# Last layer norm of a decoder step: three last passes move to ScalarE and GpSimd, three row additions from TensorE to GpSimd

**Trace summary.** How to read it: one execution, slowest core, us unless ns; L and a number is a source line. 1 busy time by engine, 2 the same in 40 slices (tenths; PEclk the granted TensorE clock), 3 DMA queues, 4 the chain that set the end, 5 groups by cost and what they waited for, 6 DMA issues and landing times.

```text
span 890.1 us, 12851 instructions
## 1 busy us (share of the span) xinstructions
PE 809.1 (91%) x5380; PEld 626.5 (70%) x5380; DVE 394.5 (44%) x716; ACT 272.0 (31%) x520; POOL 73.5 (8%) x96
## 2 busy tenths in 40 slices
PE   2899999998999999999999989988999888697885
PEld 1889999887887788999999978877533333232331
DVE  5646652986456549232323275657122211111228
ACT  6558012555144465222222250120212212111122
POOL 2200300000001100000000010002011110100000
PEclk9999999999899999999999999998999989988998
DMA  9331647213234331322232263169999999999974
GB/s 308 115 121 63 201 130 261 54 48 108 54 100 137 109 124 50 95 72 95 71 96 71 90 252 120 29 258 414 361 420 420 419 420 421 420 420 418 414 309 150
DMA packets 68362, 183.36 MB, mean 206 GB/s; under 512 B 7491, under 2 KB 42531, under 8 KB 57264
## 3 DMA queue, kind: packets, MB, share of 16 engines
q1 hardware_dynamic: 56848, 149.18, 44.8%
q0 software_dynamic: 10768, 30.93, 9.7%
q10 hardware_dynamic: 688, 2.43, 0.8%
HBM read 170.36 MB, written 25.56 MB: 220 GB/s over the span
## 4 chain that ended last, share of the span: by engine, by line
PE 68%; SPq 10%; DVE 9%; DMA 7%; ACT 4%; issue 2%; POOL 0%; DVEq 0%; POOLq 0%; ACTq 0%
PE bank L1788 16%; PE bank L1789 15%; PE bank L1790 15%; SPq L624 7%; PE bank L2193 7%; DMA wgu<-in_w_exp_up 3%; SPq L628 3%; PE bank L2217 3%; DMA ring<-in_w_out 1%; PE bank L2013 1%; PE bank L2024 1%; DMA ring<-in_w_q 1%; DMA Xg<-h_rows,idx 1%; PE bank L2031 1%; PE bank L2040 1%
## 5 line engine op out<-in xcount | busy, mean ns | idle before, releaser
L1788 PE MATMUL bank<-hT,ring 128*128 128x288 f32 (+4 forms) x608 | 182.8, 301 | 9.6 <-POOL osb L712 7.0
L1790 PE MATMUL bank<-hT,ring 128*128 128x288 f32 (+4 forms) x608 | 181.0, 298 | 0.0
L2193 PE MATMUL bank<-wgu,XT 128*64 128x512 f32 x512 | 123.8, 639 | 27.0 <-DMA wgu<-in_w_exp_up 23.5
L1788 PEld LDWEIGHTS bank<-hT,ring 128*128 128x128 f32 (+1 forms) x608 | 114.3, 188 | 14.0 <-issue 10.4
L2193 PEld LDWEIGHTS bank<-wgu,XT 128*64 128x64 f32 x512 | 42.7, 147 | 104.5 <-issue 101.3
L1790 PEld LDWEIGHTS bank<-hT,ring 128*128 128x128 f32 (+1 forms) x608 | 114.5, 188 | 0.6
L1220 DVE TENSOR_TENSOR ring<-ring,ring 128x2048 fp32r<-128x2048 f32 (+2 forms) x32 | 66.9, 2091 | 98.3 <-ACT ring L878 98.2
L878 ACT ACTIVATE ring<-ring 128x2048 fp32r<-128x2048 f32 (+2 forms) x32 | 55.1, 1724 | 108.6 <-PE bank L1790 108.6
L1709 DVE TENSOR_TENSOR act<-bank,sil 128x256 f32<-128x256 f32 x16 | 6.8, 425 | 145.4 <-PE bank L2203 122.3
L1789 PE MATMUL bank<-hlo_r,ring 128*128 128x288 f32 x240 | 70.7, 295 | 0.0
L1789 PE MATMUL bank<-osb,ring 128*128 128x296 f32 (+4 forms) x224 | 67.9, 303 | 0.0
(11 more groups left out here) (365 smaller groups left out, 1468.8 us busy)
## 6 DMA issues: line engine op xcount, KB each, us to landing
wd<-in_w_exp_down SPq DMA_DIRECT2D x32, 1024.0 KB, 26.3
wgu<-in_w_exp_gate SPq DMA_DIRECT2D x26, 1024.0 KB, 26.4
wgu<-in_w_exp_up SPq DMA_DIRECT2D x26, 1024.0 KB, 28.2
ring<-in_w_in SPq DMA_DIRECT2D x17, 1024.0 KB, 5.2
wgu<-in_w_exp_gate SPq DMA_DIRECT2D x12, 512.0 KB, 17.0
wgu<-in_w_exp_up SPq DMA_DIRECT2D x12, 512.0 KB, 18.0
expert_rows<-in_zero SPq DMA_DIRECT2D x9, 512.0 KB, 10.3
ring<-in_w_in SPq DMA_DIRECT2D x8, 512.0 KB, 5.3
```

The costliest lines, as they stand in the source:

```text
L1788: pe.matmul(out, sh, mh, start=first, stop=False)
L1790: return pe.matmul(out, sl, mh, start=False, stop=last)
L2193: ins = pe.matmul(bk[t, :].rearrange("p (h f) -> p h f", h=2), XT[:, kc, t], wgu[n][a][:, :, kc, :], start=(kc == 0), stop=(kc == KC - 1))
```

**Old kernel.**

| | us |
|---|---|
| median of 3 runs | 896.82 (893.03 to 897.83) |
| profiled execution, its own time | 891.93 |
| span of the profiled execution | 890.1 |
| VectorE busy, 865 to 872 / 872 to 880 / 880 to 887 | 6.30 / 7.79 / 6.62 |
| TensorE busy in the same three | 7.00 / 7.75 / 0.00 |
| ScalarE busy in the same three | 3.08 / 2.96 / 1.65 |
| GpSimd busy in the same three | 0.00 / 0.00 / 0.00 |

**Computes.**

```python
def layer_norm(x, g, b):
    mu = jnp.mean(x, -1, keepdims=True)
    var = jnp.mean(jnp.square(x - mu), -1, keepdims=True)
    return (x - mu) * lax.rsqrt(var + EPS) * g + b

ff = hier_moe(hp, ...)          # two experts for each row, weighted and added
hp = layer_norm(DN_ALPHA * hp + ff, ln2_g, ln2_b)
```

**Modification.** GpSimd adds the second plane to the first in place for tiles 2 to 4, and VectorE waits for it (planes_added); TensorE leaves the identity matmuls of those tiles out. For tiles 0 to 2 VectorE only makes the reciprocal; ScalarE then writes y1 / std into y0 and GpSimd adds b. Tiles 3 and 4 keep their last pass on VectorE and have a semaphore of their own for the store.

```diff
+POOL_ADDS = 2
+POOL_ENDS = 3
@@ SyncE, stores
             for i in range(TILES):
-                sp.wait_ge(y_ready, i + 1)
+                if i < POOL_ENDS:
+                    sp.wait_ge(y_ready, i + 1)
+                else:
+                    sp.wait_ge(last_ready, i - POOL_ENDS + 1)
                 dst = O[0][0, i * P:i * P + P, :] if i < 4 else O[1].rearrange("b t d -> (b t) d")
                 sp.dma_start(dst, y0[0:ROWS[i], i, :]).then_inc(y_out, 16)
@@ GpSimd, after the loop
             pool.sem_inc(loop_done, 1)
+            for i in range(POOL_ADDS, TILES):
+                rows = y0[0:ROWS[i], i, :]
+                pool.wait_ge(y_back[i], 32)
+                pool.tensor_tensor(rows, rows, y1[0:ROWS[i], i, :], ALU.add).then_inc(planes_added, 1)
+            for i in range(POOL_ENDS):
+                pool.wait_ge(ln_in, 96)
+                pool.wait_ge(y_scaled, i + 1)
+                pool.tensor_tensor(y0[:, i, :], y0[:, i, :], lnb, ALU.add).then_inc(y_ready, 1)
@@ ScalarE, for tile i
                 act.activation(rstd[0:r, i:i + 1], mv[0:r, i, 1:2], ACT.Sqrt, scale=1.0 / D, bias=epsc[0:r, 0:1])\
                    .then_inc(y_sq, 1)
+                j = i - 1
+                if 0 <= j < POOL_ENDS:
+                    act.wait_ge(inverse_ready, j + 1)
+                    act.activation(y0[:, j, :], y1[:, j, :], ACT.Copy, scale=rstd[:, 5 + j:6 + j]).then_inc(y_scaled, 1)
@@ VectorE, for tile i
                     dve.wait_ge(y_back[i], 32)
+                    if i >= POOL_ADDS:
+                        dve.wait_ge(planes_added, i - POOL_ADDS + 1)
                     for x in range(2):
@@ VectorE, for tile j = i - 1
                     dve.wait_ge(y_sq, j + 1)
-                    link(dve.reciprocal(rstd[0:r, 5 + j:6 + j], rstd[0:r, j:j + 1]))
-                    dve.scalar_tensor_tensor(y0[0:r, j, :], y1[0:r, j, :], rstd[0:r, 5 + j:6 + j], lnb[0:r, :], ALU.mult,
-                                             ALU.add).then_inc(y_ready, 1)
+                    inverse = dve.reciprocal(rstd[0:r, 5 + j:6 + j], rstd[0:r, j:j + 1])
+                    if j < POOL_ENDS:
+                        inverse.then_inc(inverse_ready, 1)
+                    else:
+                        link(inverse)
+                        dve.scalar_tensor_tensor(y0[0:r, j, :], y1[0:r, j, :], rstd[0:r, 5 + j:6 + j], lnb[0:r, :], ALU.mult,
+                                                 ALU.add).then_inc(last_ready, 1)
@@ TensorE, for tile i
-                for x in range(2):
+                for x in range(2 if i < POOL_ADDS else 0):
                     pe.matmul(sum_bank(i, x)[0:r, :], ident[0:r, 0:r], y1[0:r, i, 512 * x:512 * x + 512], start=True, stop=False)
                 for x in range(2):
                     pe.matmul(sum_bank(i, x)[0:r, :], late_hot[:, i * P:i * P + r], Yt[y_place("late")[0]][:, 512 * x:512 * x + 512],
-                              start=False, stop=True).then_inc(sum_full, 1)
+                              start=(i >= POOL_ADDS), stop=True).then_inc(sum_full, 1)
```

More of the change, by code:

```diff
@@ L459, in decoder_kernel @@
         late_in, late_ready, sum_full = sem("late_in"), sem("late_ready"), sem("sum_full")
+        planes_added, inverse_ready, y_scaled, last_ready = (sem("planes_added"), sem("inverse_ready"), sem("y_scaled"),
+                                                             sem("last_ready"))
         OUTS = [0]
```

**Outcome.** About level: a run takes 0.3% more time than it did.

Over 20 runs of each, the changed kernel takes 895.89 us and the kernel before 893.38 us: a ratio of 1.003 (1.0016 to 1.0045), that is 2.7 us slower (1.4 to 4.0); the two medians differ by 2.5 us. The forecast was 2.7 us faster. Its 894.1 us stood on the first median of before, 896.82 us of three runs, 3.4 us above that of twenty; so the time itself lies near it, and the direction is the other one. The profiled execution after took 895.16 us.

A forecast was written before the change was run, and what follows sets the result against it. VectorE was taken to set the end after the expert loop: 3.6 us off it, about 1 us eaten by GpSimd, 2.7 us left, so 896.8 - 2.7 = 894.1 us, range 889.5 to 898.0.

The forecast's parts named there:

- Three last passes at 1.20 us, 3.6 us off VectorE: After the expert loop, three of five last passes leave VectorE: 3 x 1.20 = 3.6 us, VectorE ending near 883.2.
- The dropped matmuls run ahead of VectorE and free nothing: The matmuls that the change drops were said to run ahead of VectorE, so dropping them gains nothing.
- A GpSimd pass of at most 2.56 us: A 128x512 GpSimd pass takes 1.28 us, so each of six added 128x1024 passes should take at most 2.56 us.
- GpSimd done near 883.5, and the stores of tiles 3 and 4 queue behind tile 2's: GpSimd's additions done near 876, its last passes about 883.5; last store issued near 884.5; about 1 us of 3.6 eaten.
- The strongest way to the other side: GpSimd and VectorE passes reading the same tiles slow each other: 3.8 us per GpSimd pass, about 902 us; slower by over 0.5%: 0.09.

**Why the prediction was wrong.**

Forecast was a time within half a per cent of before and 2.7 us less. The first came; the second did not, the kernel got 2.7 us slower. That the measured 895.89 us still lies near the forecast 894.1 us is luck: the 896.82 us of three runs that it was reckoned from lay 3.4 us above the median of twenty.

The main cause: GpSimd's additions and VectorE's passes with two operands in SBUF don't run at the same time, they take turns. The change put six GpSimd passes beside the VectorE passes that set the end. Five VectorE passes that had taken 1.28 us took 2.13, 1.73, 1.75, 3.18 and 3.17 us, 5.56 us more together. The three passes taken off VectorE were worth 4.01 us (measured without any GpSimd pass, with the second plane of tiles 2 to 4 and b of tiles 0 to 2 left out). The balance is 1.55 us lost, and the trace has 1.54 (from the first sum to VectorE's last pass 23.30 us instead of 21.76). Six GpSimd additions put into the kernel before, on a dead buffer and with nobody waiting for them, lengthened that stretch by 6.69 us and the time by 0.76% (0.5 to 1.0), which shows that it is neither the order of the work nor the shared tiles. The other 1.10 us of the loss came after VectorE's end, with the last store.

By the Trainium skill (SBUF — State Buffer, section "SBUF: two separate sides") the pair of ports that VectorE shares with GpSimd is an exclusive lock: of a GpSimd pass and a VectorE pass with two SBUF inputs ("only against a GpSimd op that reads SBUF") the one that starts first gets it for the whole instruction, and the other blocks. The traces agree: with the last passes alone moved, a VectorE pass begun 0.17 us behind a GpSimd pass of 2.36 us took 3.28 us; beside GpSimd fills, which read nothing, it stayed at 1.28 us, beside copies it took up to 1.86; and VectorE's sums with one operand in PSUM stayed at 0.66 to 0.69 us throughout.

Point by point:

- Three last passes at 1.20 us, 3.6 us off VectorE: right, and a little small. With the three passes gone and no GpSimd pass and no identity matmul of tiles 2 to 4, the stretch fell by 4.01 us and the time to 0.9955 (0.993 to 0.9979) of before. The 1.20 us are the gap between two starts. They leave out that the last pass began 0.19 us behind the start of the reciprocal it needs, where with the last pass gone the next sum follows 0.07 us behind that start.
- The dropped matmuls run ahead of VectorE and free nothing: wrong once the three passes are off VectorE, which is what the change aims at. With the three passes off VectorE and the identity matmuls kept, VectorE waited for TensorE and the stretch fell by 1.87 us only, in place of 4.01. Once VectorE needs 2.85 us for a tile, TensorE's two sets of matmuls, some 1.72 us each, are the slower of the two.
- A GpSimd pass of at most 2.56 us: right for a pass with no VectorE pass in its way, 2.34 to 2.36 us. In the changed kernel four of the six took some 3.3 us. VectorE's passes were priced from a stretch in which GpSimd did nothing, GpSimd's from passes that had not had to wait for VectorE, and the two were put side by side as if they added nothing to each other; that is the step that failed.
- The trace of before had the sign, right beside one of the GpSimd passes that gave the price. A VectorE subtraction of 128x128 with two SBUF operands, begun 0.16 us behind it, took 1.29 us, longer than the same subtraction of 128x1024 with GpSimd idle (1.22 us), and it ended 0.16 us behind the GpSimd pass:

```profile
24.52 1.22 DVE L1220 TENSOR_TENSOR ring<-ring,ring 128x1024 fp32r<-128x1024 f32 x1
...
29.63 1.29 POOL L712 TENSOR_TENSOR osb<-osb,hT 128x512 fp32r<-128x512 f32 x1 [8.43 <-ACT hT L895]
...
29.79 1.29 DVE L1220 TENSOR_TENSOR ring<-ring,ring 128x128 fp32r<-128x128 f32 x1
```

- GpSimd done near 883.5, and the stores of tiles 3 and 4 queue behind tile 2's: the queue was right, the time was not. The additions were to be done near 876 and were done at 877.93: the second, which was to lie mostly ahead of 872.8, could only begin at 872.27, when its rows had landed, and the third had a VectorE pass in its way. The last passes then took 3.3 us each, GpSimd was done at 887.78, and three stores were issued within 1.6 us. The last landed 4.0 us after its issue instead of 2.9, so the tail grew by 1.10 us. With VectorE's part that is 1.54 + 1.10 = 2.64 us, against 2.7 us (1.4 to 4.0) by the ratio.
- The strongest way to the other side: the engines, reading the same tiles, slow each other; 3.8 us to a GpSimd pass, 902 us: they do slow each other, at 3.3 us instead of 3.8, but not for the same tiles, since additions on a dead buffer do it too. The price was too high: a GpSimd pass runs on beside VectorE's sums from PSUM. And it was given too little weight: slower by over half a per cent had 9%, and a smaller loss had no cause named for it.

**What to carry to other kernels.**

Before moving a pass from VectorE to GpSimd, count the VectorE passes left in the same stretch that read two operands from SBUF: each one that meets a GpSimd pass costs up to the whole of that pass (here up to 2.0 us of 2.36), while VectorE passes with an operand in PSUM and ScalarE's kept their length. In such a stretch add GpSimd's passes to VectorE's two-operand passes; only the rest of VectorE's time hides GpSimd's. The six idle additions, 14 us of work at 2.36 us each, thus cost 6.69 us: neither all of it nor nothing. ScalarE could take the freed work here, and what then sets the pace has to be looked up: moving three passes to ScalarE alone gave 0.9963 of the time (0.9946 to 0.998), with b left out of those rows; a kernel that adds b elsewhere than on GpSimd was not run.

**What the runs showed of the hardware beyond that.**

- The later pass doesn't pay its full length after the turn: VectorE's passes ended 1.1 us after the GpSimd pass in their way, against 1.28 us alone, and GpSimd's 2.2 us after VectorE's, against 2.34 to 2.36 us. It looks as if the start of an instruction passed during the wait; no run shows that by itself.
- A GpSimd fill of 128x1024 took 0.95 us and left VectorE's passes at 1.28 us; as far as the one execution with fills shows, they can stand beside VectorE freely.
- ScalarE's passes of 128x1024 stayed at 1.13 to 1.15 us beside both.
